# A hybrid retention and Hyena layer on eight cores: five stages of a filter chain moved ahead of the inverse transforms, decay tables moved earlier

## The chip, the cores and the metric

The kernel is one program that runs on all 8 cores of one Trainium2 chip, each core on its own share of the tokens. The metric is device time in microseconds (us) of the slowest core. TensorE is called PE in the rows, VectorE DVE, ScalarE ACT, GpSimd POOL and SyncE SP.

## The reference, cut to what matters

The reference is one layer of a diffusion backbone: a modulated RMS norm, one wide input projection whose columns feed a retention branch and a Hyena branch, a merge by gates, an output projection, and a feed-forward block. The part that the change touches is the Hyena branch (a short filter over three neighbouring tokens, then two long convolutions by transforms), and the tables of decays that the retention needs later.

```python
u = short_conv3(hu, conv_w, conv_b, grid_w).astype(f32)
hv, hx1, hx2 = jnp.split(u, 3, axis=-1)
...
z = hx1 * long_conv(hv, kers[0], hb[0])
z = hx2 * long_conv(z, kers[1], hb[1])
y_hy = z.astype(x.dtype) @ w_hy_o
...
dmat = jnp.where(lower[None], jnp.exp(jnp.where(lower, rel, 0.0)[None] * log_g[:, None, None]), 0.0)
q_decay = jnp.exp((pos + 1.0)[None] * log_g[:, None])
```

## The kernel before

Each core holds 1536 tokens in three sets of 512: `a` and `b` (latent or prompt tokens, which make one sequence for the long convolution) and `c` (two prompts of 256 tokens). All tiles lie in one SBUF array, `arena`; small columns lie in `sm`; the eight PSUM banks are `ps0` to `ps7`.

**One list sets the order.** `stage_order()` writes out one list of 810 stages, `ORDER`. Every engine walks the same list and issues, in that order, what each stage asks of it. Nothing is reordered at run time: an engine that waits for a semaphore holds back all that stands behind it in the list. `spread(dense, side)` merges two lists evenly: it deals out the `side` stages between the `dense` ones in proportion.

**Banks.** A stage that writes PSUM takes the next bank of a ring: all eight, the low four (`LOW`, for the modulation columns and the projections) or the high four (`HIGH`, for the prompts' transforms). It waits until the engine that read the bank's last content has done so (`Banks.free`). Moving a stage therefore also changes which bank each later stage gets, and whose reading it waits for.

The change lies in the list's section `first`, 90 stages from `("edge",)` to just ahead of `("mod2",)`. In it stand:

- `hc`, the filter chain of set `c`: `hu c` (input projection of a block of 128 channels, eight matmuls, L523; ScalarE copies it out at L963), `halo_c` (GpSimd fills the two edge columns, L1600 and L1601), `cv c` (the short filter, five matmuls, L534 to L538; needs `halo_c` of its block; ScalarE scales it out at L984), and `trc` (eight small matmuls that turn a block, L555 and L556; ScalarE copies at L998).
- `conv`, the middle of the long convolution of `a` and `b`: `inv1` (inverse transform, 16 matmuls in two banks, L607). Its first one waits for `("prod", 0, 3)`, the last complex product of the first order on VectorE (six instructions, L1289 to L1297). VectorE gates each `inv1` with six instructions, L1310 to L1319; the last one of the fourth is `z1`. Then come eight `fwd 1` (second forward transform, eight matmuls in two banks each, L592), the first of which waits for `z1`; ScalarE copies them out at L1006; four `prod 1` follow on VectorE.
- `late`: `ada 12` to `ada 19`, columns of the modulation (L482, 16 narrow matmuls; VectorE adds the bias at L1218), and their loads `("load", "ada", i)`, issued by GpSimd (L1565).
- `tables`: eight stages in which ScalarE takes exponentials (L1031 to L1038) and GpSimd multiplies and adds them (L1617 to L1620). Four of them have six ScalarE instructions, four have two.
- the first four stages of `ctx`, the prompts' own transforms: `cfwd 0 0` and `cfwd 0 1` (four matmuls in four banks of `HIGH`, L633; ScalarE copies at L1013) and `cprod` on VectorE.

Behind the section follow `mod2`, the loads of four projection weights (GpSimd, L1641 to L1648), and the second inverse transforms `inv2` (L620).

Of the kernel before, what the change touches and what calls it, by code (L numbers as in the profile page):

```python
# [70 lines left out]
def spread(dense, side, upto=None):  # L71

    out, n = [], 0
    for i, stage in enumerate(dense):
        out.append(stage)
        while n < len(side) * min(i + 1, upto or len(dense)) // (upto or len(dense)):
            out.append(side[n])
            n += 1
    return out
# [46 lines left out]
def stage_order():  # L126
    o = [("win", 0), ("win", 1), ("z", 1, 0), ("z", 1, 1), ("z", 2, 0), ("z", 1, 2), ("z", 2, 1), ("mask",)]
# [49 lines left out]
    hc = [("edge",)]  # L177
# [7 lines left out]
    conv = [("inv1", tc) for tc in range(4)]  # L185
# [5 lines left out]
    for i in range(12, 20):  # L191
        late.append(("ada", i))
        if i + 3 < 20:
            late.append(("load", "ada", i + 3))
    tables = [("tables", h4, m) for h4 in range(4) for m in range(2)]
    ctx = [("cfwd", 0, 0), ("cprod", 0, 0), ("cfwd", 0, 1), ("cprod", 0, 1), ("cinv1", 0), ("cinv1", 1), ("cfwd", 1, 0), ("cprod", 1, 0), ("cfwd", 1, 1),
           ("cprod", 1, 1), ("cinv2", 0), ("cinv2", 1)]
    first = spread(hc[:36], conv) + spread(hc[36:], ctx[:4])
    first = spread(first, late + [("pause",)])
    o += spread(first, tables)  # L200
    o += [("mod2",), ("load", "wk"), ("load", "wv"), ("load", "wq"), ("load", "wg")]
    def proj(name, t):
        return [(name, t, i) for i in range(4)]
# [28 lines left out]


ORDER = stage_order()

ZW = (512, 512, 256)
# [1774 lines left out]
```

## Time and profile before

| | |
|---|---|
| median of 3 runs | 994.27 us (993.5 to 996.53) |
| the profiled execution, its own time | 991.83 us |
| its span on the slowest core (core 5) | 990.3 us |
| spans of the eight cores | 982.7 to 990.3 us |
| TensorE busy, share of the span | 894.8 us, 90% |
| VectorE, ScalarE, GpSimd busy | 458.2, 380.0 and 148.9 us |
| mean granted TensorE clock of the cores | 0.968 to 0.978 |

The profiled execution is 991.83 us, of which 990.3 lie in the span of core 5; it is 2.4 us below the median of the runs shown. Matmuls are pipelined, so a group's recorded end lies a little behind the point at which the next can start. "Idle before" is the time an engine did nothing ahead of an instruction, and the name behind the arrow is what ended last.

### The profile page before, as it was taken

The numbers are of one execution on the slowest core, as the hardware profiler recorded it, in microseconds if no ns is written. First come the engines' busy times: TensorE is split into PE (matmuls) and PEld (weight loads), VectorE is DVE, ScalarE is ACT, GpSimd is POOL, SyncE is SP. The second block draws the span as 40 slices with busy tenths as digits, with TensorE's granted clock in tenths as the row PEclk, the third lists the DMA queues.
The fourth block names the chain that finished last, engine by engine and source line by source line (L and its number), as shares of the span: only waits on it lengthen the run. The fifth ranks groups of instructions, "written<-read, shape, count | busy, mean of one in ns | idle before, by whom it ended". The sixth has DMA issues, their size and how long they took to land.

```text
span 990.3 us, 14461 instructions; the slowest of 8 cores (982.7 to 990.3 us)
## 1 busy us (share of the span) xinstructions
PE 894.8 (90%) x4722; PEld 414.7 (42%) x4722; DVE 458.2 (46%) x890; ACT 380.0 (38%) x636; POOL 148.9 (15%) x248
## 2 busy tenths in 40 slices
PE   3755979998997999988998989999999999999994
PEld 0211444443453445544544434444444444444442
DVE  3694453646536715846676654541123222322224
ACT  3537334453465336465356443431114111231111
POOL 4526326211235300010000200200000000000000
PEclk9998789999999999999999999999999999999998
DMA  9979921231534980592242299999220002100022
GB/s 163 206 103 153 187 85 49 78 122 22 65 49 75 156 128 1 118 135 47 86 141 73 54 202 171 202 158 163 41 54 1 32 32 75 33 11 32 33 85 96
DMA packets 76914, 91.98 MB, mean 93 GB/s; under 512 B 3016, under 2 KB 54920, under 8 KB 76586
## 3 DMA queue, kind: packets, MB, share of 16 engines
q0 software_dynamic: 50032, 45.88, 33.4%
q1 hardware_dynamic: 26810, 45.18, 14.8%
q8 instruction: 41, 0.67, 0.3%
q14 instruction: 31, 0.25, 0.1%
HBM read 121.19 MB, written 15.73 MB: 138 GB/s over the span
## 4 chain that ended last, share of the span: by engine, by line
PE 81%; DVE 7%; ACT 4%; issue 3%; DMA 2%; POOL 2%; DVEq 0%; ACTq 0%; POOLq 0%; SPq 0%
PE ps L829 23%; PE ps L840 12%; PE ps L523 7%; PE ps L783 7%; PE ps L670 5%; PE ps L810 4%; PE ps L502 3%; PE ps L799 3%; PE ps L592 3%; PE ps L663 2%; PE ps L607 2%; PE ps L620 1%; ACT arena L1092 1%; DMA arena<-pw 1%; POOL arena L1576 1%
## 5 line engine op out<-in xcount | busy, mean ns | idle before, releaser
L829 PE MATMUL ps<-arena 128*128 128x512 bf16 x1056 | 228.9, 379 | 0.0
L829 PEld LDWEIGHTS ps<-arena 128*128 128x128 bf16 x1056 | 103.4, 98 | 125.6 <-issue 1.7
L1521 DVE TENSOR_TENSOR arena<-ps,arena 128x512 bf16<-128x512 f32 x66 | 45.7, 692 | 164.4 <-PE ps L829 161.9
L840 PE MATMUL ps<-arena 128*128 128x512 bf16 x528 | 114.5, 379 | 0.0
L523 PE MATMUL ps<-arena 128*128 128x512 bf16 x288 | 78.9, 420 | 18.8 <-DVE sm L1218 14.3
L1124 ACT ACTIVATE arena<-ps 128x512 f32<-128x512 f32 x66 | 39.3, 595 | 143.9 <-PE ps L829 143.7
L783 PE MATMUL ps<-arena 128*128 128x512 bf16 x384 | 91.4, 393 | 3.0 <-ACT arena L1104 3.0
L1497 DVE SCALAR_TENSOR_TENSOR arena<-ps,sm,arena 128x512 f32<-128x512 f32 x48 | 35.9, 751 | 96.9 <-PE ps L840 86.4
L840 PEld LDWEIGHTS ps<-arena 128*128 128x128 bf16 x528 | 51.6, 98 | 62.3
L1113 ACT ACTIVATE arena<-arena 128x512 f32<-128x512 f32 x48 | 30.2, 630 | 118.3 <-DVE arena L1497 99.2
L670 PE MATMUL ps<-arena 128*128 128x512 bf16 x288 | 65.8, 379 | 0.0
L783 PEld LDWEIGHTS ps<-arena 128*128 128x128 bf16 x384 | 38.1, 101 | 50.0 <-issue 10.0
L523 PEld LDWEIGHTS ps<-arena 128*128 128x128 bf16 x288 | 29.3, 104 | 60.5 <-issue 36.6
L1470 DVE SCALAR_TENSOR_TENSOR arena<-arena,ps 128x512 f32<-128x512 f32 x48 | 32.2, 686 | 38.2 <-PE ps L799 30.1
L858 ACT ACT_TABLE_LOAD x32 | 41.1, 1283 | 22.3 <-DVE arena L1497 20.2
L799 PE MATMUL ps<-arena 128*128 128x512 bf16 x192 | 45.4, 379 | 0.0
L810 PE MATMUL ps<-arena 128*128 128x512 bf16 x192 | 42.1, 379 | 0.2 <-DVE arena L1477 0.2
L1104 ACT ACTIVATE arena<-ps 128x512 f32<-128x512 f32 x48 | 27.8, 594 | 37.7 <-PE ps L783 37.5
L670 PEld LDWEIGHTS ps<-arena 128*128 128x128 bf16 x288 | 27.4, 98 | 29.5
L1678 POOL DMA_DIRECT2D arena<-w_f x12 | 10.5, 908 | 186.3 <-DVE arena L1462 134.0
L455 PE MATMUL ps<-arena 128*128 128x512 bf16 x40 | 22.3, 592 | 16.3 <-DVE sm L1218 6.9
L984 ACT ACTIVATE arena<-ps,sm 128x512 bf16<-128x512 f32 x36 | 25.8, 745 | 27.5 <-PE ps L548 18.3
(223 smaller groups left out, 1207.4 us busy)
## 6 DMA issues: line engine op xcount, KB each, us to landing
arena<-w_in POOLq DMA_DIRECT2D x11, 1024.0 KB, 17.6
arena<-w_f POOLq DMA_DIRECT2D x10, 1024.0 KB, 31.7
arena<-w_ada POOLq DMA_DIRECT2D x16, 512.0 KB, 6.8
arena<-xT SPq DMA_DIRECT2D x3, 2048.0 KB, 24.5
arena<-xT SPq DMA_DIRECT2D x24, 256.0 KB, 5.5
x1s<-arena SPq DMA_DIRECT2D x24, 256.0 KB, 7.7
arena<-x1s SPq DMA_DIRECT2D x24, 256.0 KB, 2.6
yT<-arena SPq DMA_DIRECT2D x24, 256.0 KB, 2.1
```

The costliest lines, as they stand in the source:

```text
L523: ins = pe.matmul(ps, lhsT=WHU[:, k, ch * 128:(ch + 1) * 128], rhs=HT[t][:, k, :], start=k == 0, stop=k == 7)
L670: ins = pe.matmul(ps, lhsT=w[:, k, h * 128:(h + 1) * 128], rhs=HT[t][:, k, :], start=k == 0, stop=k == 7)
L783: ins = pe.matmul(ps, lhsT=w[oc // 4][:, k, oc % 4 * 128:(oc % 4 + 1) * 128], rhs=HT[t][:, k, :], start=k == 0, stop=k == 7)
L799: ins = pe.matmul(ps, lhsT=w[:, k, oc * 128:(oc + 1) * 128], rhs=src[:, k, :], start=k == 0, stop=k == 3)
L810: ins = pe.matmul(ps, lhsT=WO[:, k, oc * 128:(oc + 1) * 128], rhs=MIXT[:, k, :], start=k == 0, stop=k == 7)
L829: ins = pe.matmul(ps, lhsT=w[cb][:, k, c:c + 128], rhs=HT[t][:, k, :], start=k == 0, stop=k == 7)
L840: ins = pe.matmul(ps, lhsT=WF2[k][:, oc * 128:(oc + 1) * 128], rhs=UT[:, k, :], start=k == 0, stop=k == 21)
L858: act.preload_act_table_set(name)
L1124: act.activation(out=SA[ch % 2], in_=B["fa", t, ch], func=AF.Silu).then_inc(A.sem, 1); A("fa", t, ch)
L1470: v.scalar_tensor_tensor(out=tg, in0=tg, scalar=1.0, in1=B["y", t, oc, i], op0=ALU.add, op1=ALU.mult).then_inc(V.sem, 1); V("m", t, oc, i)
L1497: v.scalar_tensor_tensor(out=out, in0=B[stage, t, oc], scalar=g, in1=old, op0=ALU.mult, op1=ALU.add).then_inc(V.sem, 1); V(what, t, oc)
L1521: v.tensor_tensor(out=UT[:, ch, :], in0=B["fb", t, ch], in1=SA[ch % 2], op=ALU.mult).then_inc(V.sem, 1); V("ut", t, ch)
```

## The change

Three numbers and one call change in `stage_order()`; the stages themselves are the same, and so is every instruction. The first five stages of `hc` (`edge`, `hu c 0`, `halo_c 0`, `hu c 1`, `halo_c 1`) stand ahead of the merge with `conv`; the merge takes `hc[5:38]` in place of `hc[:36]`, so that the tail of `hc` that is merged with `ctx` is two stages shorter; and the tables are merged into the first 40 stages alone.

```diff
-    first = spread(hc[:36], conv) + spread(hc[36:], ctx[:4])
+    first = hc[:5] + spread(hc[5:38], conv) + spread(hc[38:], ctx[:4])
     first = spread(first, late + [("pause",)])
-    o += spread(first, tables)
+    o += spread(first[:40], tables) + first[40:]
```

TensorE at the start of the section, from the last matmuls of the first forward transform: before,

```order
L592 MATMUL ps4<-arena 128x512 x3
L523 MATMUL ps5<-arena 128x512 [waits act_done] x8
L607 MATMUL ps6<-arena 128x512 [waits act_done,d_ti,dve_done]
L607 MATMUL ps6<-arena 128x512 x7
L607 MATMUL ps7<-arena 128x512 [waits act_done]
L607 MATMUL ps7<-arena 128x512 x7
```

and now,

```order
L523 MATMUL ps5<-arena 128x512 [waits act_done] x8
L523 MATMUL ps6<-arena 128x512 [waits act_done]
L523 MATMUL ps6<-arena 128x512 x7
L523 MATMUL ps7<-arena 128x512 [waits act_done]
L523 MATMUL ps7<-arena 128x512 x7
L534 MATMUL ps2<-arena 128x512 [waits act_done,pool_done]
L535 MATMUL ps2<-arena 128x2x128
L536 MATMUL ps2<-arena 128x2x128
L537 MATMUL ps2<-arena 128x2x128
L538 MATMUL ps2<-arena 128x2x128
L607 MATMUL ps0<-arena 128x512 [waits act_done,d_ti,dve_done]
```

Three projections (L523) and one filter (L534 to L538) now stand ahead of the first inverse transform (L607) where one projection stood.

TensorE near the end of the section, at the first transform of the prompts (`cfwd 0 0`): before,

```order
L633 MATMUL ps4<-arena 128x512 [waits d_tc,act_done]
L633 MATMUL ps5<-arena 128x512 [waits act_done]
L633 MATMUL ps6<-arena 128x512 [waits act_done]
L633 MATMUL ps7<-arena 128x512 [waits act_done]
L555 MATMUL ps6<-arena 128x128 [waits act_done]
L556 MATMUL ps6<-arena 128x128
```

and now,

```order
L633 MATMUL ps4<-arena 128x512 [waits d_tc,act_done]
L633 MATMUL ps5<-arena 128x512 [waits act_done]
L633 MATMUL ps6<-arena 128x512 [waits act_done]
L633 MATMUL ps7<-arena 128x512 [waits act_done]
L523 MATMUL ps7<-arena 128x512 [waits act_done]
L523 MATMUL ps7<-arena 128x512 x7
L482 MATMUL ps0<-arena 128x2 [waits act_done,d_wb4]
```

`trc 7` (L555 and L556, eight small matmuls) has gone ahead of the four L633, and the last projection, `hu c 11` in bank `ps7`, now follows the fourth of them directly.

ScalarE just ahead of the second inverse transforms: before,

```order
L1013 CAST arena<-ps4 128x512 [waits pe_done]
L1013 CAST arena<-ps5 128x512 [waits pe_done]
L1013 CAST arena<-ps6 128x512 [waits pe_done]
L1013 CAST arena<-ps7 128x512 [waits pe_done]
L984 ACTIVATE arena<-ps1,sm 128x512 [waits pe_done]
L984 ACTIVATE arena<-ps2,sm 128x512 [waits pe_done]
L1037 ACTIVATE arena<-arena,sm 128x128 [waits pool_done]
L1038 ACTIVATE arena<-arena,sm 128x128
L1022 COPY arena<-ps3 128x512 [waits pe_done]
```

and now,

```order
L984 ACTIVATE arena<-ps1,sm 128x512 [waits pe_done]
L1013 CAST arena<-ps4 128x512 [waits pe_done]
L1013 CAST arena<-ps5 128x512 [waits pe_done]
L1013 CAST arena<-ps6 128x512 [waits pe_done]
L1013 CAST arena<-ps7 128x512 [waits pe_done]
L984 ACTIVATE arena<-ps2,sm 128x512 [waits pe_done]
L1022 COPY arena<-ps3 128x512 [waits pe_done]
```

The four copies of `cfwd 0 1` (L1013) now stand between the last two filter outputs (L984), and the last table (L1037, L1038) is gone from here.

## Rows read from the trace of the kernel before

**Rows 1.** Spans and granted clocks of the cores: the slowest core.
```profile
core 5: 990.3 us, clock 0.977
```

**Rows 2.** Busy time by stretch: us, busy (x count) of PE, PEld, DVE, ACT, POOL; PEclk.
```profile
232.25:313.52 81.27, 67.95 (x486) 35.53 (x485) 41.73 (x73) 43.08 (x89) 24.45 (x53) 0.98 0.44 59
238.00:241.00 3.00, 3.00 (x9) 1.10 (x8) 0.00 (x0) 0.00 (x0) 0.97 (x1) 0.54 0.30 25
```

**Rows 3.** Timeline of PE, start of the section: start us, us, what, idle before.
```profile
228.79 3.62 PE L592 MATMUL ps<-arena 128*128 128x512 bf16 x16
232.25 1.89 PE L523 MATMUL ps<-arena 128*128 128x512 bf16 x8
237.69 5.12 PE L607 MATMUL ps<-arena 128*128 128x512 bf16 x16 [3.55 <-DVE arena L1297]
242.65 1.89 PE L523 MATMUL ps<-arena 128*128 128x512 bf16 x8
```

**Rows 4.** Timelines of ACT and POOL, the first projection and its edges.
```profile
234.28 0.59 ACT L963 CAST arena<-ps 128x512 bf16<-128x512 f32 x1 [1.20 <-PE ps L523]
...
235.33 0.67 POOL L1601 COPY arena<-arena 128x2 bf16<-128x2 bf16 x1
```

**Rows 5.** Timeline of PE, middle of the section.
```profile
255.40 3.62 PE L607 MATMUL ps<-arena 128*128 128x512 bf16 x16
...
259.96 0.54 PE L482 MATMUL ps<-arena 128*128 128x2 bf16 x16
261.61 1.89 PE L592 MATMUL ps<-arena 128*128 128x512 bf16 x8 [1.11 <-DVE sm L1218]
...
272.30 1.02 PE L592 MATMUL ps<-arena 128*128 128x512 bf16 x4 [1.26 <-DVE sm L1218]
...
278.81 0.54 PE L482 MATMUL ps<-arena 128*128 128x2 bf16 x16 [0.93 <-ACT arena L1006]
```

**Rows 6.** Timeline of DVE: the last gating, then the first and last instruction of a product.
```profile
260.86 0.42 DVE L1319 TENSOR_TENSOR arena<-arena 128x512 bf16<-128x512 bf16 x1
...
267.79 0.69 DVE L1289 TENSOR_TENSOR arena<-arena 128x1024 bf16<-128x1024 bf16 x1 [6.45 <-ACT arena L1006]
...
271.39 0.69 DVE L1297 TENSOR_TENSOR arena<-arena 128x1024 bf16<-128x1024 bf16 x1
```

**Rows 7.** Timeline of PE, end of the section.
```profile
301.37 0.81 PE L633 MATMUL ps<-arena 128*128 128x512 bf16 x3 [0.80 <-ACT arena L984]
303.17 0.22 PE L555 MATMUL ps<-arena 128*128 128x128 bf16 x1 [0.98 <-ACT arena L1013]
...
305.34 0.54 PE L482 MATMUL ps<-arena 128*128 128x2 bf16 x16
306.40 0.38 PE L534 MATMUL ps<-arena 128*128 128x512 bf16 x1 [0.53 <-DVE sm L1218]
...
310.90 0.38 PE L534 MATMUL ps<-arena 128*128 128x512 bf16 x1 [2.44 <-POOL arena L1620]
...
313.52 7.07 PE L620 MATMUL ps<-arena 128*128 128x512 bf16 x32 [1.14 <-ACT arena L984]
```

**Rows 8.** Timeline of ACT, end of the section.
```profile
300.45 0.78 ACT L984 ACTIVATE arena<-ps,sm 128x512 bf16<-128x512 f32 x1 [0.59 <-PE ps L538]
301.13 2.27 ACT L1013 CAST arena<-ps 128x512 bf16<-128x512 f32 x4
```

**Rows 9.** Timeline of DVE, end of the section.
```profile
305.98 0.16 DVE L1218 TENSOR_TENSOR sm<-ps,sm 128x4 f32<-128x4 f32 x1 [4.15 <-PE ps L482]
...
310.49 0.15 DVE L1218 TENSOR_TENSOR sm<-ps,sm 128x4 f32<-128x4 f32 x1
```

**Rows 10.** One source line, L1565: the eight loads of modulation weights, from issue to landing.
```profile
DMA to landing us min/median/max: 5.7/5.9/6.0
```

**Rows 11.** Waits of PE from 318 us to the end, the longest: total, times, longest one.
```profile
PE ps L772 <- ACT arena L1092: 10.4, 7, 3.1
```

**Rows 12.** Busy time by stretch, two stretches outside the section.
```profile
112.00:116.00 4.00, 4.00 (x41) 1.74 (x40) 3.48 (x9) 0.00 (x0) 1.54 (x2) 0.50 0.56 77
760.00:780.00 20.00, 20.00 (x94) 9.09 (x93) 5.47 (x8) 4.59 (x7) 0.00 (x0) 1.00 0.07 27
```

## The prediction

> **What bounds the kernel now.** First the spans of the cores, for the slowest one, core 5 [rows 1]; I read all the rest on it; the timelines of the other seven show the same waits in the same places (on core 2 the longest of the end is split in two), so one core speaks for all. Then the busy times of the 81.3 us that the change reorders: TensorE is busy 68.0 us of them, no other engine above 43.1 [rows 2]. TensorE does the same matmuls before and after, so only its waits can move. Then the timeline of TensorE, which names each wait and its end [rows 3, 5, 7]. Last the waits behind the section: the largest is for ScalarE's L1092, and the view's other six rows name ScalarE or VectorE, none a DMA [rows 11], so what the section gains should reach the end.
>
> What I call the walk below is the new list followed stage by stage, each stage with the duration that the rows give it and with the bank that it takes. One convention: a group's recorded end lies 0.16 us behind the point at which the next could start (228.79 + 3.62 = 232.41, yet the next starts at 232.25 [rows 3]). A wait therefore costs its idle time + 0.16. Unhindered, 16 wide matmuls take 3.46 us from start to start, so eight take 1.73 and four 0.86.
>
> **Term 1, the start.** Before, TensorE runs `hu c 0` and stands 3.55 us for the last product, `prod 0 3` (L1297) [rows 3]: cost 3.71. After that idle time the clock is granted at 0.54, nearly the lower of its two levels (1.2 of 2.4 GHz), from 238 to 241 us [rows 2], and `inv1 0` takes 4.96 from start to start (237.69 to 242.65), where 3.46 is usual: 1.50 more. Now three projections (3 x 1.73) and one filter (0.66, half of a filter and a turn, 1.10 together: from 255.40 + 3.46 to 259.96 [rows 5]; the filter has the wider matmuls) stand there: 232.25 + 5.19 + 0.66 = 238.10, behind 237.69 when the product frees it. The filter needs `halo_c 0`, done at 236.0 [rows 4], and would start at 237.44. No idle time, so no low clock. **Gain 5.21.** GpSimd's load of `ada 12` still waits for the same product, and `halo_c 1` now queues behind it and the first table; `cv c 1` needs that only at 246.9, some 5 us later. `cv c 1` follows `inv1 1` at once in the bank of its first half: VectorE's gating frees it about 0.15 late. **Cost 0.15.**
>
> **Term 2, the middle.** `fwd 1 0` waits for `z1`. From the end of the fourth `inv1` to `fwd 1 0` it takes 261.61 - 258.86 = 2.75 us; VectorE's last gating ends at 261.28 [rows 5, 6]. Before, a filter, a turn and `ada 12` (1.10 + 0.40) lay in it, wait 1.25. Now `ada 12` stands ahead of `inv1 3`, so 1.10 covers it: wait 1.65. The load of `ada 12` is no limit: issued at 238.4 and landed 5.9 later [rows 10], used at about 253. Three waits fall away: the second half of `fwd 1 1` (1.26 + 0.16), whose bank `ada 13` had filled and VectorE emptied only behind a product; `ada 14`, for ScalarE's copy of the transform just ahead of it (0.93 + 0.16 [rows 5]); and a turn directly behind `ada 15` (0.67, the pattern of 305.34 to 306.40 in rows 7: 1.06 us where 0.40 of work stands), with 0.22 at `ada 17`. One of this pattern comes: `trc 3` takes the bank of `ada 14` directly behind it. The walk has VectorE free at 270.75 (ScalarE's copy of `fwd 1 1` at 266.3, a product of 4.3 us [rows 6]) and `ada 14` on TensorE at 270.6, so only the pattern's 0.66 is paid. Before: 1.25 + 1.42 + 1.09 + 0.67 + 0.22 = 4.65; now 1.65 + 0.66 = 2.31. **Gain 2.34.**
>
> **Term 3, the tables.** They go from the whole section to its first 48, on ScalarE and GpSimd. ScalarE is idle 38 of 81 us [rows 2]; the walk finds no copy that comes late for its bank: the table behind `hu c 6` holds the copy of `fwd 1 2` back by about 1.6 us, and its banks are wanted 5 us later. **Cost 0.** If that cover fails, a product starts 1.6 us later and so does what stands behind it on VectorE, at worst once. GpSimd's loads of `ada 13` to `ada 19` are issued between tables; each lands at least 8 us before its use.
>
> **Term 4, the end.** Before, five waits: 0.80, 0.98, 0.53, 2.44 and 1.14 [rows 7], with 0.16 each 6.7 us. The 2.44 is put down to GpSimd, but its bank is that of `ada 19`, and VectorE's L1218 for it ends at 310.64, behind a product of the prompts [rows 9]. It falls away: `ada 18` and `ada 19` no longer have the product ahead of a filter that needs their bank. What is late next is ScalarE:
> - `cfwd 0 0` now follows `cv c 8` and `trc 7` and takes their banks. A filter's output is copied 0.92 after its start and frees the matmul 0.92 later (300.45 to 301.37 [rows 7, 8]): wait 0.9, as before.
> - `hu c 11` takes the bank of the fourth L633 at once. ScalarE's four copies take 0.57 each, 2.27 in all [rows 8]; they start when `trc 7` is copied. Walk: copies 294.3 to 296.5, `hu c 11` at 296.9, TensorE free at 295.0. Wait 1.85 (before, the turn stood here and waited 1.14). Bounds: 0.5, if the copies keep up with the matmuls, to 2.6, four copies + 0.33.
> - `cv c 9` behind `ada 18`: 0.66, as before.
> - `ada 19` now takes the bank of `cv c 10` directly: two outputs on ScalarE, wait 1.2 by 2 x 0.92 less 0.66. Bounds 0.9 and 1.8.
> - `inv2 0` needs the last filter output, which has four copies ahead of it: from the start of `cfwd 0 1` 0.5 to the first copy, 2.27 for four and 0.92 to the release is 3.7, less the work of 0.86 + 0.66: wait 2.2. Bounds: 1.3 as before, to 3.2 with the copies a filter later.
>
> Now 0.9 + 1.85 + 0.66 + 1.2 + 2.2 = 6.8. **Cost 0.1**: one wait goes and two grow.
>
> **Behind the section.** `mod2` and the second products end 0.2 us later against `inv2 0` than before, with no bank that needs them. The four weight loads no longer stand behind the last tables and are issued some 16 us earlier, so they can only land earlier against their use, and TensorE did not wait for them before. SyncE's two state loads follow `ada 19`, 6 us earlier, and are not waited for. Cost 0.
>
> **Sum:** 5.21 - 0.15 + 2.34 - 0.1 = 7.3; with the 0.1 that rounding leaves open, I take **7.2 us**. `inv2 0` would start at 306.3 in place of 313.5. The profiled execution goes from 991.83 to 984.6. The runs' median lies 2.4 us above that execution, which I keep: 994.27 - 7.2 = **987.1 us**. About 3.0 us (0.3%) is what a measurement of this kernel can tell from no change.
>
> **The rivals.**
> - *Forecast, 0.76:* as above, 985.6 to 988.6.
> - *ScalarE's queue costs more, 0.13.* For it: all three new waits of the end stand in a row on ScalarE, and the walk's margin at `trc 3` is 0.15 us. Price: the upper bounds, 0.75 + 0.6 + 1.0 at the end and about 1.5 in the middle, leave 3.4 to 5: 989.3 to 990.9. Against it: the copies' durations are steady to 0.1 us.
> - *The end waits less, 0.04.* The lower bounds, 1.35 + 0.3 + 0.9, give a gain of 9.7: 984.6.
> - *The gain is taken back later, or the filler does not fill, 0.05.* A later wait for a weight would hold the end where it was: 994.3. Against it: no wait behind the section is for a DMA [rows 11]. If `cv c 0` itself waited for its edges, term 1 would shrink, but they are done 1.4 us early.
> - *The clock falls and stays low, 0.02, slower.* The mechanism: TensorE is granted the 1.2 GHz level though it is busy, as from 112 to 116 us, where it is busy 4.00 of 4 at 0.50 [rows 12]; the place: behind the waits at the end, where 0.9 + 1.85 us stand within 4 us. At that level each us of work costs one more. It decides from 7.2 + 3.0 = 10.2 us of work at half speed; twenty of them, up to the first key projections, give 994.27 - 7.2 + 20 = 1007. Against it: waits of 0.80, 0.98, 2.44 and 1.14 stood there before and the stretch from 760 to 780 us, all busy, is granted 1.00 [rows 12]. The Trainium skill has a rule that points the same way (TensorE: Matmul & The Clock Gate, Part 1: The HAM clock gate): a current limiter takes a die to 13/16 of its clock when three of its cores run dense matmuls. By that, an estimate from the page's figure, 65 us of matmul work would take 15 us longer and the time be 1002. The trace does not bear it out: the 20 us of unbroken matmuls on eight cores stand at 1.00.
>
> **How the numbers follow.** Faster by more than 3.0 us are the first three cases, 0.93. The fourth is no change, 0.05; the last is slower, 0.02. The range runs from 984.6, the lower bounds' case, to 990.5, which takes in nearly all of the second case, and the runs' own scatter of about 1 us; some 0.1 to 0.15 is left outside.
>
> **What would show it.** Right: no idle time and no low clock ahead of `inv1 0` (a wait there of over 1 us fails term 1); a wait of 1.5 to 1.9 at `fwd 1 0` for L1319; no wait in `fwd 1 1`; waits for ScalarE of about 1.7 at `hu c 11` and 2.0 at `inv2 0`; the 2.44 gone; `inv2 0` at 306 to 307. Wrong: `inv2 0` there but a span that is not 7 us shorter; or waits at the end that add up to 9 or more.

## The result, and the profile after

The change takes the median from 993.62 us (991.82 to 996.53, 6 runs) to 986.74 us (985.5 to 990.37, 6 runs), ratio 0.9935 with a 95% interval of 0.9911 to 0.9959. The kernel is faster by some 6.9 us. Runs in which the chip granted one die a lower clock and took longer are left out of all medians and comparisons.

The profiled execution took 985.5 us, with a span of 984.0 us on the slowest core, now core 6:

```profile
core 5: 983.3 us, clock 0.964
core 6: 984.0 us, clock 0.978
core 7: 977.1 us, clock 0.978
```

TensorE's timeline of that core, start of the section (it answers to [rows 3]):

```profile
228.72 3.62 PE L592 MATMUL ps<-arena 128*128 128x512 bf16 x16
232.18 5.34 PE L523 MATMUL ps<-arena 128*128 128x512 bf16 x24
237.36 0.38 PE L534 MATMUL ps<-arena 128*128 128x512 bf16 x1
...
238.02 3.61 PE L607 MATMUL ps<-arena 128*128 128x512 bf16 x16
```

Three projections and the filter fill the place where 3.55 us were idle, `inv1 0` follows with nothing between, and its 16 matmuls take 3.61 us in the row where they took 5.12. The middle and the end, the rows that waited (they answer to [rows 5, 7]):

```profile
259.51 1.89 PE L592 MATMUL ps<-arena 128*128 128x512 bf16 x8 [1.30 <-DVE arena L1319]
...
271.38 0.22 PE L555 MATMUL ps<-arena 128*128 128x128 bf16 x1 [0.53 <-ACT arena L1006]
...
292.99 0.38 PE L633 MATMUL ps<-arena 128*128 128x512 bf16 x1
...
293.72 1.07 PE L633 MATMUL ps<-arena 128*128 128x512 bf16 x3 [0.36 <-ACT arena L984]
...
296.14 1.89 PE L523 MATMUL ps<-arena 128*128 128x512 bf16 x8 [1.35 <-ACT arena L1013]
...
298.94 0.38 PE L534 MATMUL ps<-arena 128*128 128x512 bf16 x1 [0.53 <-DVE sm L1218]
...
301.55 0.54 PE L482 MATMUL ps<-arena 128*128 128x2 bf16 x16 [1.14 <-ACT arena L984]
...
305.40 7.07 PE L620 MATMUL ps<-arena 128*128 128x512 bf16 x32 [1.76 <-DVE arena L1289]
```

The 2.44 is gone, and so are the 1.26 inside `fwd 1 1` and the 0.93 at `ada 14`. The last row's label names VectorE's L1289, but what `inv2 0` waited for is the filter output on ScalarE, behind four copies (it answers to [rows 8]):

```profile
293.94 2.06 ACT L1013 CAST arena<-ps 128x512 bf16<-128x512 f32 x4
...
302.42 2.05 ACT L1013 CAST arena<-ps 128x512 bf16<-128x512 f32 x4 [1.12 <-PE ps L633]
304.33 0.81 ACT L984 ACTIVATE arena<-ps,sm 128x512 bf16<-128x512 f32 x1
```

The section's busy times (they answer to [rows 2]):

```profile
232.18:305.40 73.22, 66.16 (x486) 35.21 (x485) 40.44 (x71) 42.67 (x89) 29.73 (x60) 1.00 0.50 63
```

In what follows **the section** is the time from the start of `hu c 0` to the start of `inv2 0`, and **the rest** is the time from the first key projection (L670), 15.5 us behind `inv2 0`, to the end of the program. No part of the change touches the rest.

The section took 81.27 to 81.67 us on the eight cores before. Now it takes 73.21 to 73.23 on six, and 74.87 and 74.86 on cores 5 and 7. Core 5 shows why; first its timeline, then its busy times in pieces of 2 us:

```profile
291.73 3.54 PE L523 MATMUL ps<-arena 128*128 128x512 bf16 x8 [1.36 <-ACT arena L1013]
```
```profile
290.00:292.00 2.00, 0.64 (x3) 0.14 (x2) 0.69 (x2) 1.58 (x4) 0.00 (x0) 0.92 0.00 0
292.00:294.00 2.00, 2.00 (x6) 0.76 (x5) 0.00 (x0) 0.00 (x0) 0.00 (x0) 0.50 0.00 0
294.00:296.00 2.00, 1.64 (x20) 0.76 (x17) 0.24 (x2) 0.53 (x1) 0.00 (x0) 0.73 0.00 0
```

The wait at `hu c 11` is the same as on core 6, but behind it the clock is granted at 0.50 and the eight matmuls take 3.54 us in place of 1.89.

The slowest core's account, core 5 before against core 6 after: 0.1 less ahead of the section, 8.05 less in it (81.27 to 73.22), nothing between it and the key projections, and 1.8 more in the rest (661.2 to 663.0). That is 6.3, the fall of the span from 990.3 to 984.0. So the section gave more than forecast, and the rest, which should have kept its length, took some back.

### The profile page after: what moved, and what is told of

Same layout as the page of the kernel before. It is cut to its first block, busy times and chain, and to the rows that moved or that the text cites. A ratio compares the mean times of both kernels' runs of the same rounds, so it can differ in the third digit from the quotient of the medians.

```text
span 984.0 us, 14461 instructions; the slowest of 8 cores (977.1 to 984.0 us)
## 1 busy us (share of the span) xinstructions
PE 893.9 (91%) x4722; PEld 414.4 (42%) x4722; DVE 457.5 (46%) x890; ACT 379.2 (39%) x636; POOL 148.4 (15%) x248
## 4 chain that ended last, share of the span: by engine, by line
PE 81%; DVE 6%; DMA 5%; ACT 4%; issue 3%; SPq 0%; POOL 0%; DVEq 0%; ACTq 0%; POOLq 0%
PE ps L829 23%; PE ps L840 12%; PE ps L523 8%; PE ps L783 7%; PE ps L670 5%; PE ps L810 4%; DMA arena<-xT 4%; PE ps L502 3%; PE ps L799 3%; PE ps L592 3%; PE ps L663 2%; PE ps L620 1%; PE ps L607 1%; ACT arena L1092 1%; DMA x1s<-arena 1%
## 5 line engine op out<-in xcount | busy, mean ns | idle before, releaser
L523 PE MATMUL ps<-arena 128*128 128x512 bf16 x288 | 79.4, 424 | 20.2 <-DVE sm L1218 14.3
L670 PE MATMUL ps<-arena 128*128 128x512 bf16 x288 | 65.8, 379 | 0.0
L523 PEld LDWEIGHTS ps<-arena 128*128 128x128 bf16 x288 | 29.5, 105 | 63.8 <-issue 39.6
L670 PEld LDWEIGHTS ps<-arena 128*128 128x128 bf16 x288 | 27.4, 98 | 29.5
L984 ACT ACTIVATE arena<-ps,sm 128x512 bf16<-128x512 f32 x36 | 25.9, 746 | 25.8 <-PE ps L548 18.8
```

The source lines that it names most:

```text
L523: ins = pe.matmul(ps, lhsT=WHU[:, k, ch * 128:(ch + 1) * 128], rhs=HT[t][:, k, :], start=k == 0, stop=k == 7)
L670: ins = pe.matmul(ps, lhsT=w[:, k, h * 128:(h + 1) * 128], rhs=HT[t][:, k, :], start=k == 0, stop=k == 7)
```

## The experiments

The theory: the section's waits, taken one by one, make the gain. The first rival is that the end's waits for ScalarE set what is left; the second is that the rest depends on the change. The first four kernels undo parts of the change or make one part alone, the next three take out the waits that are left, and the last five are on the rest.

**Stages moved, tables as before.**

```diff
-    o += spread(first[:40], tables) + first[40:]
+    o += spread(first, tables)
```

> The filter stages ahead and the second transforms two stages later, as in the change, but the decay tables spread over the whole section as before. Theory 1 (the stages do it all, the tables are hidden work): TensorE runs ahead of the first inverse transform without idle time and at full clock, the middle is as in the change, and only the end is up to 0.8 us longer, because the fourth table stands ahead of two filter outputs on ScalarE. From the start of hu c 0 to the start of inv2 0: 73.2 to 74.0 us, where the change has 73.2 and the kernel before 81.3. Theory 2 (tables off the end of the section are worth 2 us or more): 75.2 us or more.

Three runs took 984.65, 985.43 and 986.35 us; the section took 74.01 to 74.04 us on six cores and 74.85 and 74.87 on two, whose clock fell at the wait of `ada 19`. Theory 1 (73.2 to 74.0) held, at the very top of its range. Start and middle are those of the change to 0.01 us. The 0.8 us lie at the end, where the tables stand between ScalarE's copies: `ada 19` waits 1.93 us where the change has 1.14. So the moved stages make 7.25 of the 8.05 (81.27 to 74.02 us), and the early tables 0.8.

**Tables moved, stages as before.**

```diff
-    o += spread(first, tables)
+    o += spread(first[:40], tables) + first[40:]
```

> The decay tables alone moved into the first 40 stages; all other stages in the order before. Theory 1: TensorE's order is that of before, the wait of 3.55 us and the low clock after it stay, the wait of 2.44 for VectorE's addition behind a product stays, and from hu c 0 to inv2 0 it takes 80.7 to 81.5 us (before 81.3). Theory 2: the waits for ScalarE near the end shrink and it takes 79.3 us or less.

This missed: the section took 82.16 to 82.58 us, 0.9 longer than before, and its two runs 995.39 and 995.84 us. The wait ahead of `inv1 0` and the low clock behind it stand as before. Most of the 0.9 lies in the middle: the second half of `fwd 1 1` waits 1.93 us for the addition of `ada 13`, where it waited 1.26 (core 1, TensorE; it answers to [rows 5]):

```profile
268.86 1.02 PE L592 MATMUL ps<-arena 128*128 128x512 bf16 x4 [1.93 <-DVE sm L1218]
```

VectorE's product ahead of that addition starts 0.46 us later into the section than before and is itself 0.4 us longer. The end has this (core 6, TensorE):

```profile
309.37 0.38 PE L534 MATMUL ps<-arena 128*128 128x512 bf16 x1 [2.31 <-DVE sm L1218]
...
312.83 7.35 PE L620 MATMUL ps<-arena 128*128 128x512 bf16 x23 [1.78 <-DVE arena L1295]
```

The longest wait of the end stays at 2.31 though no table stands near it any more, and its releaser is now VectorE's L1218: that the 2.44 was never GpSimd's, as term 4 read it, is shown. On five cores the clock also fell some 80 us into the section, behind the 2.31, and the 15.5 us from `inv2 0` to the key projections took 17.54 to 17.96. In these kernels early tables pay only with the stages moved.

**One inverse transform behind one projection more.** From the kernel before:

```diff
+    first.remove(("inv1", 0))
+    first.insert(first.index(("halo_c", 1)) + 1, ("inv1", 0))
```

> The kernel before, with one more projection (hu c 1) ahead of the first inverse transform and no filter. Theory 1, first part (the start's gain is filled idle time): the wait is 3.55 - 1.73 = 1.82 us. Second part (the clock falls for the long idle time and comes back on its own): after 1.8 us of idle time the clock is granted full and the first inv1 takes 3.46 us, so that the start gives 1.73 + 1.5 = 3.2 of its 5.2 us; the section then takes about 78 us. Rival: the low clock is not due to the length of the wait but to the change from projections to transforms; then the first inv1 takes about 5.0 us again and the section about 79.5 us.

Core 6, TensorE:

```profile
232.71 7.07 PE L609 MATMUL ps<-arena 128*128 128x512 bf16 x31 [1.82 <-DVE arena L1299]
```

The wait is 1.82 us, half of 3.55, and the matmuls behind it run at the full clock. The section took 78.03 to 78.26 us. With one projection (1.73) moved, 3.2 us are gained: the 1.73 and the 1.50 of low clock. The two halves of term 1 are both shown. Its one run took 991.96 us, no less than the kernel before: on its slowest core, core 1, the rest took 664.9 us. And on core 4 the clock fell at the end, where the waits are those of the kernel before (0.80, 0.98, 0.52, 2.44 and 1.14); the stretch behind `inv2 0` took 18.3 us there in place of 15.5.

**The change with the old order at the end.**

```diff
+    end = first.index(("ada", 17))
+    first[end:] = [("ada", 17), ("cv", "c", 8), ("cfwd", 0, 0), ("trc", 7), ("hu", "c", 11), ("ada", 18), ("cprod", 0, 0), ("halo_c", 11), ("cv", "c", 9),
+                   ("cfwd", 0, 1), ("ada", 19), ("cv", "c", 10), ("cv", "c", 11), ("cprod", 0, 1), ("pause",)]
```

> The change, with the last stages (from ada 17 on) in the order before: cfwd 0 0 ahead of trc 7, the product cprod 0 0 ahead of two filters, ada 19 directly ahead of cv c 10. Theory 1 (the end changes one kind of wait into another and gives nothing): the wait of about 2.4 us at cv c 10 is back, those of 1.36 at hu c 11 and 1.76 at inv2 0 shrink to 0 and about 1.1, and hu c 0 to inv2 0 takes 73.7 us, within 0.6 of the change's 73.2. Rival (the new end is part of the gain): 75 us or more.

On two cores the section took 73.83 us, as by the theory. On the other six it took 75.2 to 76.0, as by the rival, and on four of them the stretch behind `inv2 0` took 17.7 to 18.1 as well. The one run to be compared took 986.0 us. Core 6:

```profile
300.13 0.38 PE L537 MATMUL ps<-arena 128*128 128x512 bf16 x1 [2.39 <-DVE sm L1221]
...
303.42 8.83 PE L623 MATMUL ps<-arena 128*128 128x512 bf16 x29 [1.78 <-DVE arena L1298]
```

The wait at `cv c 10` is back, 2.39 here and 2.31 on the cores whose clock stayed up, and `inv2 0` waits 1.78 here and 1.40 there, where about 1.1 was expected. In waits alone the new end is worth 0.6 us; what else it saves is the low clock behind them, 1.3 to 4.4 us on six of eight cores.

**The middle: one projection ahead of `fwd 1 0`, `ada 14` later.** From the change:

```diff
+    move(("hu", "c", 5), ("trc", 1))
+    move(("ada", 14), ("fwd", 1, 3))
```

> The change, with hu c 5 moved ahead of the first second-order transform (fwd 1 0) and ada 14 moved behind fwd 1 3. Theory (a wait lasts until its releaser is done, and work put ahead of it is free): the wait of 1.30 us for the last gating goes, since 1.73 us of matmuls now cover it, and so does the 0.53 of the turn that took ada 14's bank; hu c 0 to inv2 0 takes 73.2 - 1.46 - 0.67 = 71.1 us. Rival (VectorE's chain of products sets the length of the middle, so the waits reappear ahead of the end): 72.5 us or more.

The wait for `z1` is gone, and `ada 14` waits 0.53 us itself. On the four cores whose clock stayed up the section took 71.78 to 71.81, 1.4 less than the change and 0.7 over the forecast. On the others it took 74.2 to 75.1, for instance core 2:

```profile
291.49 3.01 PE L528 MATMUL ps<-arena 128*128 128x512 bf16 x8 [1.36 <-ACT arena L1018]
```

The wait at `hu c 11` is again 1.36; in the first profile of the change it cost the clock on two cores, here on four, and it cost more: 2.4 to 3.3 us where it was 1.65. The one run took 988.68 us with a slowest span of 987.1, no less than the change's. On those four cores the clock at the end took more than the middle had given.

**The end: the prompts' transforms earlier, the last filters in a row.** From the change (the two products' waits for their buffers follow the new order):

```diff
+    first = [s for s in first if s not in (("cfwd", 0, 0), ("cprod", 0, 0))]
+    first.insert(first.index(("fwd", 1, 5)) + 1, ("cfwd", 0, 0))
+    first.insert(first.index(("ada", 16)) + 1, ("cprod", 0, 0))
+    end = first.index(("fwd", 1, 7)) + 1
+    first[end:] = [("cfwd", 0, 1), ("prod", 1, 3), ("ada", 17), ("hu", "c", 10), ("halo_c", 10), ("ada", 18), ("cv", "c", 8), ("trc", 7), ("cprod", 0, 1),
+                   ("hu", "c", 11), ("halo_c", 11), ("cv", "c", 9), ("cv", "c", 10), ("cv", "c", 11), ("ada", 19), ("pause",)]
```

> The change, with cfwd 0 0 moved behind fwd 1 5 and its product behind ada 16, cfwd 0 1 directly behind fwd 1 7, and then the last filters one behind the other, with ada 18 and ada 19 between them (the products wait for the one that is now ahead of them). Theory (the end's 6.2 us of waits are ScalarE's eight copies and two additions behind them, in the wrong places): about 1.5 us of them remain and hu c 0 to inv2 0 takes 68.5 us, to 70 if the copies now hold the middle back. Rival (ScalarE and VectorE have no room before, so the waits only move): 72 us or more.

The section took 69.19 to 69.50 us on all cores, 0.7 to 1.0 over the point forecast and inside its range; on core 0 the clock fell behind `inv2 0`, for 1.5 us. One run took 980.91 us, with a slowest span of 979.4.

**Both together.**

> Both together. Theory: hu c 0 to inv2 0 takes 66.4 us, to 68, of which 64.8 are matmuls without a wait; nothing behind inv2 0 changes, and the time is 5 to 7 us below the change's and 12 to 14 below that of the kernel before. Rival: what stands behind inv2 0 takes longer (products of the prompts end later, weights land later) and gives back 3 us or more, to be seen between inv2 0 and the first key projection, 15.5 us now.

The section took 67.73 to 67.76 us on all eight cores, 1.3 over the forecast and inside its range, and the clock fell on none of them in it. The waits of its end (core 4, TensorE):

```profile
297.57 0.38 PE L545 MATMUL ps<-arena 128*128 128x512 bf16 x1 [0.54 <-POOL arena L1616]
...
299.81 2.53 PE L631 MATMUL ps<-arena 128*128 128x512 bf16 x11 [1.03 <-DVE sm L1237]
```

Four runs took 977.32 to 981.77 us, five of the change on the same chip 984.52 to 986.96. The ratio to the kernel before there is 0.977, interval 0.964 to 0.990, and wide because that kernel's own runs came at 992 and at 1006; its two lowest, 992.18 and 992.50, lie some 13 us above. So it beats both kernels, by about what was forecast. In the section, 5.5 us of the waits that the change had left are gone, and on some cores another 1.6 of low clock.

**The rest: the change again.**

> The change itself again, for its time beside the one above and for the stretches that it does not touch. Theory: from hu c 0 to inv2 0 73.2 us, on a core where the clock falls at hu c 11 74.9; the stretch from the first key projection to the end is 657 to 665 us on all kernels, set by the landing of the writes of x1s and not by the change, so its mean over the cores is 660 +- 1. Rival (the weights that are now loaded 16 us earlier lengthen it): mean 661 or more again, as in the first profile (661.4, before 659.3).

Median 985.5 us (984.52 to 986.96, 5 runs). The rest took 662.4 us in the mean of the cores where I expected 659 to 661: a miss, and the rival's number came. Its reason, the earlier loads, is not shown. The section took 73.21 to 73.22 us, 74.85 on one core. Three kernels followed on one chip.

> The kernel before once more, for the stretch from the first k projection (the L670 row behind the second inverse transform) to the end of the program, which no part of the change touches. Mean over the eight cores so far: 659.3 us before, 659.6 to 660.7 in four kernels that undo a part of the change, 661.4 and 662.4 in two profiles of the change. Theory S (scatter: the stretch depends on when the writes of x1s happen to land): this second profile comes out anywhere between 658.5 and 662.5, and the order of the three kernels of this call isn't the old one. Theory C (the change lengthens the stretch): 659 to 660 here, 661 or more for the change.

> The change with its stages moved and the tables spread as before, once more. The section 73.8 to 74.1 us on the cores whose clock stays up. Mean of the untouched stretch: theory S 658.5 to 662.5; theory C, in which the early tables lengthen it, 659 to 660.

> The change for the third time. The section 73.2 us, 74.9 where the clock falls at hu c 11. Mean of the untouched stretch: theory S 658.5 to 662.5, theory C 661 to 662.5. If all three of this call lie within 1 us of one another, C is out as far as a single profile can tell; if the change is again over 1.5 above both others, S is hard to hold.

They took 991.23, 984.91 and 988.15 us in one run each. The rest's means were 659.6 us before, 659.9 with the tables spread and 660.5 for the change. Over all profiles the change has 661.5 on 24 cores, the kernel before 659.5 on 16 and the one with the tables spread 659.7 on 16. A single profile can't tell them apart; the rows can. Here is the wait of 3.1 us for L1092 [rows 11], some 125 us behind the first key projection, in the second profile of the kernel before (core 6) and in the change (core 6):

```profile
450.53 0.38 PE L772 MATMUL ps<-arena 128*128 128x128 bf16 x4 [3.11 <-ACT arena L1092]
450.75 3.62 PE L783 MATMUL ps<-arena 128*128 128x512 bf16 x16
454.21 0.22 PE L758 MATMUL ps<-arena 128*128 128x128 bf16 x1
```
```profile
446.19 0.59 PE L772 MATMUL ps<-arena 128*128 128x128 bf16 x4 [3.09 <-ACT arena L1092]
446.58 4.84 PE L783 MATMUL ps<-arena 128*128 128x512 bf16 x16
451.26 0.22 PE L758 MATMUL ps<-arena 128*128 128x128 bf16 x1
```

It is the same wait, ahead of the same work, and behind it the change runs at the low clock: 5.07 us from start to start where 3.68 stood, 1.4 us more. So it is on 17 of the 24 cores profiled with the change, and on none of the 16 before nor of the 16 with the tables spread. By the count that is 17/24 x 1.4 = 1.0 us of the mean's 2.0.

One thing marks these cores beforehand. Some 20 us earlier TensorE waits 2.6 us for the same L1092, and behind that wait the clock falls on nearly all cores (106 of the 112 profiled). The 16 matmuls there, on a core of the kernel before (core 0) and on the core of the change shown above (core 6):

```profile
434.15 5.18 PE L783 MATMUL ps<-arena 128*128 128x512 bf16 x16
```
```profile
427.96 5.30 PE L783 MATMUL ps<-arena 128*128 128x512 bf16 x16
```

Over all 14 profiles, 112 cores, the clock fell behind the 3.1 us wait on the 38 on which these 16 matmuls took 5.30 us or more, and on none of the 74 on which they took 5.29 or less. So the cores are told apart by that earlier place at the latest, not by what stands between the two waits. What tells them apart there is not shown.

Up to the 3.1 us wait the stretches of the change and of the kernel before agree to 0.05 us in the mean. The remainder, 1.0 us, lies further on, at waits such as this one (core 6 of the change, pieces of the chain of waits in order of time):

```profile
565.74 9.27 DMA x1s<-arena
...
578.73 5.30 PE ps L783 x16
```

TensorE waits 2.8 us there, through VectorE and ScalarE, for a write of `x1s` to land, and again the clock is low behind it (5.30 for 16 matmuls). The waits of this line late in the program add up to 0 to 4.7 us over the profiled cores of all kernels. What of the remainder is the change's and what is scatter stays open.

**The rest: does the time of the wait decide?** From the change, four matmuls more ahead of the first key projection:

```diff
+            for _ in range(extra):
+                pe.matmul(ps, lhsT=w[:, 0, h * 128:(h + 1) * 128], rhs=HT[t][:, 0, :], start=True, stop=True)
```

> The change, with four matmuls of 128x512 more (0.86 us, their result is overwritten at once) ahead of the first k projection. The section stays 73.2 us. Some 110 us behind it there is a wait of 3.1 us for ScalarE in every kernel. After it the 16 matmuls of h2 of set c take 3.62 us on all 16 cores of the two profiles of the kernel before and all 16 of the two with the tables spread as before, but 4.80 to 4.92 us, at the lower clock, on 17 of 24 cores of the three profiles of the change, with the same rows ahead of it. The kernel with the tables spread reaches that place 0.8 us later after the section's start. Theory D (when the wait comes, counted from the section, decides): with 0.86 us added the clock falls there on at most 2 of 8 cores, and the stretch from the k projection takes 660 to 661 with the four matmuls in it or 659.5 to 660.5 without. Theory T (the early tables, through the transfers that they move, decide): it falls on 5 or more of 8 cores, as in the change, and the stretch is 661 to 662.5 plus 0.86. Time: D 985 to 987, T 986 to 988.5, so the clock's rows tell them apart, not the time.

The clock fell on three of eight cores, between the two forecasts, and where it fell it stayed low longer (core 1):

```profile
445.08 0.59 PE L774 MATMUL ps<-arena 128*128 128x128 bf16 x4 [3.12 <-ACT arena L1094]
445.46 6.35 PE L785 MATMUL ps<-arena 128*128 128x512 bf16 x16
```

The rest took 660.3 us without the four matmuls, and the kernel 986.25 us in the median of four runs with them, against 986.74 for the change: 0.86 us more work, and no difference that can be measured. The rows ahead of the 3.1 us wait were not the same, as the expectation has it: here too the three cores are those with 5.30 us behind the earlier wait. That the early tables alone decide (theory T) does not hold either: the clock fell at this place on two cores of the kernel with one transform moved, whose tables stand as before. (With the early tables alone it fell on three, in the three kernels that changed the middle, the end and both on five, seven and one.) The 0.86 us changed how long the low clock lasted (6.35 to 6.39 us for the 16 matmuls, where all 17 cores of the change took 4.80 to 4.98). That it changed how many cores fell isn't shown: the three profiles of the change had four, seven and six. What picks the core stays open.

## Why the prediction was right, and where it was not

The fall forecast was 7.2 us, and 6.9 was measured. In the section terms 1 and 2 and the mechanism of term 4 were right; behind the section a step failed, and the agreement in the total is in part luck, as the terms show.

- **Term 1, 5.21 less 0.15: right.** No idle time and no low clock ahead of `inv1 0`, and the kernel with one projection moved shows the wait and the clock as separate parts.
- **Term 2, 2.34: right, 0.2 too small.** `z1` cost 1.46 in place of 1.65 and `trc 3` 0.69 as forecast; the three waits named are gone.
- **Term 3, the tables at cost 0: right in sum, wrong in kind.** They are worth 0.8 us at the end of the section with the stages moved, and cost 0.9 without. The term looked only at the copies that they would now delay, not at those that they had delayed; the sum took no harm, as term 4 was worked out with the tables gone. That they cost nothing in the middle holds with the stages moved alone: without, a wait in `fwd 1 1` grew by 0.7.
- **Term 4, a cost of 0.1: the mis-sized term.** `cfwd 0 0` and `hu c 11` together cost 2.29 (from 292.99 to 296.14, less 0.86 of work) where 2.75 was forecast. Of this `hu c 11` has 1.51 (1.85): the four copies on ScalarE took 2.06 us, not the 2.27 of [rows 8], and it followed the last of them by 0.14, not by the walk's 0.4. The prediction called the copies' durations steady to 0.1 us, but the next four in the trace of before, at 308.80, took 2.03. `cfwd 0 0` has the other 0.78 (0.9). `cv c 9` cost 0.69 (0.66), `ada 19` 1.30 (1.2) and `inv2 0` 1.92 (2.2). In all 6.2 where 6.8 was forecast: a gain of 0.5, not a cost. The mechanism, ScalarE's queue in place of VectorE's, was the one named, and the end went a quarter of the way (0.6 of 2.55 us) to the rival in which it waits less.
- **The section** so gained 8.05 where 7.2 was forecast, and `inv2 0` started at 305.4, ahead of the 306 to 307 named.
- **"What the section gains should reach the end": this step failed.** I had written that a span not 7 us shorter would be wrong, and it is 6.3 shorter. I had counted waits for what is behind the section and no clock. The waits up to the 3.1 us one are the same; the clock behind it is not, 1.4 us on 17 of 24 cores. On the two slowest cores the rest gave back 1.8 us of the 8.05, and the profiled execution fell by 6.3 us, not 7.2. That 986.74 stands so near 987.1 is luck in part: two misses of opposite sign, and a kernel before whose median over six runs is 993.62, not the 994.27 that the sum started from.
- **The rival of the falling clock** gave the right place, behind `cfwd 0 0` and `hu c 11`, and the wrong size: the clock fell there on two cores of eight (four of 24 over the three profiles), for 1.65 us, and came back. I had said that the old waits of 0.80, 0.98, 2.44 and 1.14 spoke against it. They cost no clock on the 16 cores of the kernel before, but the kernel with one transform moved has the same waits and lost its clock behind them on one core of eight, and the one with the old end, with waits close to them, on six. So they were weak evidence. The rule that I took from the Trainium skill (TensorE: Matmul & The Clock Gate, Part 1: The HAM clock gate), a clock of 13/16 under dense matmuls, doesn't show in these profiles either: the section's 73 us of core 6 were granted at 1.00, and its falls on the other cores go to 0.50.

## What to carry to other kernels

Price an idle time on TensorE with the clock behind it: 3.55 us of idle time cost 5.2 here, and filling half of it gave back both that half and the whole of the low clock at that place. When stages move, walk the engine that empties the banks as well as the one that fills them, and count what the moved work no longer delays. And don't take a stretch behind the change for unchanged because its instructions and waits are: compare its matmul durations core by core.

## What the runs showed that I had not expected

- The same program, with the same wait of 1.36 us ahead of the same eight matmuls, keeps its clock on six cores and loses it on two (1.89 against 3.54 us), on four of 24 over three profiles. With 1.4 us less ahead of it, it lost it on four of eight.
- A wait of 1.82 us on its own (the kernel with one transform moved) cost no clock on any core at that place, while the row of shorter waits of the old end (on core 6 1.02, 0.98, 0.53, 2.39 and 1.78) did on six cores, and 0.36 and 1.36 in the change on some. Waits close together can cost more than their sum, though not on every core nor in every kernel.
- A wait of 3.1 us cost 0 or 1.4 us with the same work around it, and 2.9 after a shift of 0.86 us (from L772 to the next L758, 445.08 to 451.65, is 6.57 where 3.68 stood). On all 112 cores the matmuls behind a wait 20 us earlier tell which it will be.
